# Pooling branch: the gate multiply moved from VectorE to ScalarE and GpSimd

### What is the reference?

```python
def multiscale_pool(u, pool_w, pool_scale):
    ...
    for g, w in enumerate(POOL_WINDOWS):          # (2, 4, 8, 16)
        ...
        outs.append(win / cnt - ug[:, :, g])
    m = jnp.stack(outs, axis=2)
    y = jnp.einsum('bsgc,gcd->bsgd', m, pool_w.astype(jnp.float32)).reshape(b, s, POOL_WIDTH)
    return (y * pool_scale.astype(jnp.float32)).astype(u.dtype)

def even_mixer(h, w_in, pool_w, pool_scale, w_out):
    ...
    pool = multiscale_pool(pu, pool_w, pool_scale) * jax.nn.silu(gb)
    return jnp.concatenate([att, pool], axis=-1) @ w_out
```

### Which lines change?

The product of the pool matrix leaves PSUM through ScalarE, which applies the channel scale and writes f32 into one of two buffers `ev` in SBUF. GpSimd multiplies that buffer onto the gate. VectorE no longer has the `gate` step between its sums. The wait of the pool matmul on `i_gb`, and so on the release of the PSUM bank, is now on ScalarE's copy. ScalarE takes the last copy before its first exponential of `attend`. GpSimd's load of `wo1`, its other loads and, for b = 1, its two memsets of `xb` come after the multiplies in its order.

```diff
+            ev = [Y[:, 2624:3136], Y[:, 3136:3648]]
...
                 def pools(b):
...
-                    def gate(q):
-                        g, c = pool_at[q]
-                        e.wait_ge(i_pmm, 16 * b + q + 1)
-                        e.wait_ge(i_act, 64 * b + 32 + 2 * q + 2)
-                        e.scalar_tensor_tensor(out=gbT[:, g, c * 512:(c + 1) * 512], in0=psf[2 + q % 2][:], scalar=pscale[:, g:g + 1],
-                                               in1=gbT[:, g, c * 512:(c + 1) * 512], op0=ALU.mult, op1=ALU.mult).then_inc(i_gb, 1)
...
-                        if q >= 1:
-                            gate(q - 1)
...
-                    gate(15)
...
                     loadw("wo0", b)
-                    e.wait_ge(i_mm, mm + 96)
-                    loadw("wo1", b)
+                    for q in range(16):
+
+                        g, c = pool_at[q]
+                        if q == 15:
+                            e.wait_ge(i_mm, mm + 96)
+                            loadw("wo1", b)
+                        e.wait_ge(i_gb, 16 * b + q + 1)
+                        x = gbT[:, g, c * 512:(c + 1) * 512]
+                        e.tensor_tensor(out=x, in0=ev[q % 2], in1=x, op=ALU.mult).then_inc(i_gp, 1)
...
+                    def pooled(q):
+
+                        e.wait_ge(i_pmm, 16 * b + q + 1)
+                        if q >= 2:
+                            e.wait_ge(i_gp, 16 * b + q - 1)
+                        e.activation(out=ev[q % 2], in_=psf[2 + q % 2][:], func=AF.Copy, scale=pscale[:, pool_at[q][0]:pool_at[q][0] + 1]).then_inc(i_gb, 1)
+
                     for q in range(16):
...
                         e.activation(out=gbT[:, g, c * 512:(c + 1) * 512], in_=bk, func=AF.Silu).then_inc(i_act, 1)
+                        if q:
+                            pooled(q - 1)
+                    pooled(15)
```

More of the change, by code:

```diff
@@ L189, in build @@
         n_g, n_sq, n_rt, n_rc, n_hb, n_tr, n_ht = [sem("n_" + k) for k in ("g", "sq", "rt", "rc", "hb", "tr", "ht")]
-        i_c, i_rs, i_cp, i_ms, i_mm, i_act, i_dve, i_rot, i_r2, i_rp, i_qk, i_lv, i_halo, i_pmm, i_gb, i_ch = [
-            sem("i_" + k) for k in ("c", "rs", "cp", "ms", "mm", "act", "dve", "rot", "r2", "rp", "qk", "lv", "halo", "pmm", "gb", "ch")]
+        i_c, i_rs, i_cp, i_gp, i_mm, i_act, i_dve, i_rot, i_r2, i_rp, i_qk, i_lv, i_halo, i_pmm, i_gb, i_ch = [
+            sem("i_" + k) for k in ("c", "rs", "cp", "gp", "mm", "act", "dve", "rot", "r2", "rp", "qk", "lv", "halo", "pmm", "gb", "ch")]
         w_ld = [sem(f"w_ld{i}") for i in range(3)]
@@ L563, in choose @@
                     if b == 0:
-                        e.wait_ge(i_ms, 1)
+                        e.wait_ge(p_pool, 1)
                     e.tensor_tensor(out=selall[:, :, :, 0:8].rearrange("p i h n -> p h i n"), in0=gm,
@@ L815, in attend @@
                         e.wait_ge(a_ri, 16 * b + hq + 1)
-                        if hq:
-                            e.wait_ge(a_ga, 16 * b + hq)
+                        e.wait_ge(*((a_ga, 16 * b + hq) if hq else (i_gp, 16 * (b + 1))))
                         e.tensor_tensor(out=ot, in0=psf[2 + hq % 2][:], in1=rinv, op=ALU.mult).then_inc(a_ot, 1)
@@ L956, in _ @@
                 loadw("k", 0)
-                e.memset(selall, 0.0).then_inc(i_ms, 1)
+                e.memset(selall, 0.0).then_inc(p_pool, 1)
                 e.dma_start(out=onesm, in_=cd["onesm"][:, :, :]).then_inc(a_cp, 16)
@@ L1341, in setup_act @@
                         e.wait_ge(p_dve, at["ca", q])
-                        e.wait_ge(p_pool, 2)
+                        e.wait_ge(p_pool, 3)
                         if q:
@@ L1369, in hq_sum @@
                         e.wait_ge(a_pv, oi + [n for n in range(NI) if 4 * items[n][0] + items[n][1] == hq][-1] + 1)
-                        if hq:
-                            e.wait_ge(a_ri, 16 * b + hq)
+                        e.wait_ge(*((a_ri, 16 * b + hq) if hq else (i_gp, 16 * (b + 1))))
                         e.activation(out=lns, in_=psf[4 + hq % 2][:], func=AF.Ln).then_inc(a_ln, 1)
```

### What does the profiler show before the change?

How to read it: one execution, slowest core, us unless ns; L and a number is a source line. 1 busy time by engine, 2 the same in 40 slices (tenths; PEclk the granted TensorE clock), 3 DMA queues, 4 the chain that set the end, 5 groups by cost and what they waited for, 6 DMA issues and landing times.

```text
span 1607.7 us, 24260 instructions; the slowest of 8 cores (1582.3 to 1607.7 us)
## 1 busy us (share of the span) xinstructions
PE 1385.0 (86%) x7106; PEld 680.1 (42%) x7248; DVE 880.4 (55%) x1287; ACT 759.2 (47%) x1447; POOL 576.7 (36%) x451
## 2 busy tenths in 40 slices
PE   4799787889899997869988898999867889998697
PEld 2344333444344443335554344554323445553243
DVE  2466475432232646748886964653376927652553
ACT  3525525877343364257775651234454631235543
POOL 0163001443463620021002543443543435552726
PEclk9999999999899999989999999999988999999999
DMA  7733105322585111040224659695119898883137
GB/s 207 143 51 60 27 1 102 111 65 68 164 282 105 27 27 27 1 81 1 86 93 152 222 158 205 150 245 134 27 27 271 291 187 192 198 178 73 27 126 267
DMA packets 141614, 195.20 MB, mean 121 GB/s; under 512 B 29120, under 2 KB 104656, under 8 KB 141264
## 3 DMA queue, kind: packets, MB, share of 16 engines
q1 hardware_dynamic: 94272, 157.29, 32.8%
q0 software_dynamic: 47216, 36.35, 16.0%
HBM read 164.93 MB, written 48.23 MB: 133 GB/s over the span
## 4 chain that ended last, share of the span: by engine, by line
PE 56%; DVE 16%; issue 9%; ACT 7%; DMA 6%; SPq 2%; POOL 2%; DVEq 1%; ACTq 0%; POOLq 0%; another core or an unknown queue 0%
PE psd L1046 8%; PE psd L1660 6%; PE psf L1660 6%; PE psd L1233 5%; PE psd L1769 5%; DVE hT L627 4%; PE psf L1046 4%; DVE Y L605 3%; PE psd L1705 2%; PE psd L1044 2%; PE psd L1755 2%; PE psd L1742 2%; DVE hb L772 2%; PE psd L1215 2%; PE psf L326 2%
## 5 line engine op out<-in xcount | busy, mean ns | idle before, releaser
L1046 PE MATMUL psd<-hT,wr 128*128 128x512 bf16 x830 | 196.7, 379 | 3.7 <-ACT Y L1313 2.2
L1215 PE MATMUL psd<-R,Vt 128*128 128x512 bf16 (+3 forms) x308 | 109.8, 356 | 31.7 <-ACT R L1387 29.3
L1387 ACT ACTIVATE R<-psd 128x512 bf16<-128x512 f32 (+3 forms) x214 | 112.3, 537 | 39.0 <-PE psd L1190 21.2
L997 POOL TENSOR_TENSOR gaT<-Y,gaT 128x512 bf16<-128x512 f32 x32 | 38.1, 1191 | 245.0 <-DVE Y L818 245.0
L1046 PEld LDWEIGHTS psd<-hT,wr 128*128 128x128 bf16 x848 | 82.5, 98 | 100.8 <-issue 5.0
L1660 PE MATMUL psd<-hT,wr 128*128 128x512 bf16 x495 | 121.0, 383 | 4.7 <-ACT Vt L336 1.9
L1660 PE MATMUL psf<-hT,wr 128*128 128x512 bf16 x499 | 120.3, 380 | 2.4 <-DVE gbT L1887 1.7
L388 ACT ACTIVATE qkT<-psd 128x1024 bf16<-128x1024 f32 x64 | 65.6, 1024 | 113.7 <-PE psd L1233 61.3
L408 POOL TENSOR_TENSOR Y<-Y 128x1024 f32<-128x1024 f32 x32 | 76.8, 2403 | 106.6 <-DVE Y L402 106.6
L1216 PE MATMUL psd<-R,onesb 128*128 128x512 bf16 (+3 forms) x317 | 112.8, 356 | 2.3 <-ACT R L1387 1.6
L968 POOL TENSOR_TENSOR qkT<-Y 32x512 bf16<-32x512 f32 x64 | 80.6, 1260 | 78.7 <-DVE Y L512 78.5
(11 more groups left out here) (232 smaller groups left out, 3017.3 us busy)
## 6 DMA issues: line engine op xcount, KB each, us to landing
out<-Y SPq DMA_DIRECT2D x32, 512.0 KB, 3.8
out<-qkT SPq DMA_DIRECT2D x32, 512.0 KB, 3.7
Y<-x SPq DMA_DIRECT2D x26, 512.0 KB, 5.9
wr<-e_w_in POOLq DMA_DIRECT2D x12, 1024.0 KB, 10.8
xb<-x SPq DMA_DIRECT2D x22, 512.0 KB, 4.3
Y<-blob_scratch SPq DMA_DIRECT2D x32, 320.0 KB, 5.7
qkT<-x SPq DMA_DIRECT2D x16, 512.0 KB, 6.2
R<-tab_scratch SPq DMA_DIRECT2D x32, 256.0 KB, 5.4
```

What stands on the lines that cost most here:

```text
L1046: ins = e.matmul(psf[4 + n % 3][:], lhsT=w[:, k, m * 128:(m + 1) * 128], rhs=hT[:, k, c * 512:(c + 1) * 512], start=(k == 0), stop=(k == 7))
L1215: e.matmul(psf[2 + hq % 2][:, off:512], lhsT=Vt[:, kt, h * 128:(h + 1) * 128], rhs=PT[n % 3][:, off:512], start=(kt == 0), stop=last)
L1387: e.activation(out=PT[n % 3][:, off:512], in_=(psf[0], psf[1], psf[6])[n % 3][:, off:512], func=AF.Exp, scale=scale).then_inc(a_p, 1)
```

### How fast was the old version?

| what | before |
|---|---|
| median of three runs | 1608.84 us |
| the profiled execution | 1609.71 us |
| its span on the slowest core (core 0) | 1607.7 us |
| busy PE / DVE / ACT / POOL over the span | 86% / 55% / 47% / 36% |
| pools of b = 0, 183 to 262 us: busy PE / DVE / ACT / POOL | 61.60 / 57.30 / 26.26 / 2.86 of 79 us |
| pools of b = 1, 610 to 687 us: busy PE / DVE / ACT / POOL | 62.80 / 57.30 / 24.36 / 0.00 of 77 us |

### Did it help?

New time over old: 0.9902, so faster.

The kernel became faster by about one per cent: 1591.32 us against 1608.67 us (medians), ratio 0.9902 with a 95% interval of 0.9876 to 0.9929. A time of a kernel is the median of all its runs unless said otherwise, while a ratio compares only runs in which no die was slowed at a lower clock, so the two can differ a little.

The account below looks back on a forecast made before the run. It took TensorE's 33.7 us wait for VectorE's sums as the bound and some 9 us as left under full contention; about 13 us of gain, with copies and memsets roughly cancelling, gave 1596 us, range 1581 to 1611 us.

Parts of the forecast that it names:

- a gain of 13 us: Whole kernel: part of GpSimd's multiplies falls into VectorE's idle time, so about 13 us are won, giving 1596 us.
- TensorE waits 33.7 us for VectorE: Pool matmul, both sequences: TensorE waits 25.8 + 7.9 us for VectorE's sums, about all the change can win.
- The gate step costs VectorE 1.5 us: VectorE's pool step: 0.80 us idle plus 0.75 us multiply go, 32 x 1.5 = 48 us of its order.
- If each multiply holds VectorE up for its whole length: Pools, GpSimd's multiply beside VectorE's sums: 1.23 of 1.5 us a step return, leaving some 9 us (32 x 0.3).
- The row behind this term: Profile rows: a 128x1024 VectorE operation from SBUF took 2.82 us beside GpSimd's multiply, one from PSUM 1.28 us.
- the bounds of 9 and 33.7 us: Gain in the pools: some 9 us if multiplies hold VectorE up fully, at most TensorE's whole 33.7 us wait.
- ScalarE's last copy costs about 1 us before each attention: End of each pool stage: ScalarE's last copy stands before the first exponential, about 1 us each.
- GpSimd's later memsets give about as much back: GpSimd's memsets, placed later by the change, give back an amount similar to the last copies' cost.
- The strongest way to no gain: Pools: multiplies stall VectorE 0.3 to 0.5 us a step beyond their length; the kernel takes 1609 to 1615 us.

### Why was the prediction right in its outcome and off in its sizes?

The prediction was 1596 us, a gain of 13 us; measured were 1591.3 us and, by the ratio, a gain of 15.8 us.

**The main cause.** The gain comes from the wait that left VectorE's order, not from the multiply that left VectorE. Before, VectorE stood after every step's sums until TensorE had made that step's pool product, and only then began the next sums; TensorE in turn waited for the sums. Neither could run ahead: a step took the longer of the two chains, and the slack of the two-token window could not be spent on the 16-token window. Over one round of the four windows the pool matmuls followed each other by 5.7, 4.9, 4.1 and 3.7 us before, and by 3.8, 4.0, 3.7 and 3.7 us once VectorE multiplied one step later. Other kernels show the cause. With the multiply kept on VectorE and only placed behind the next sums, the kernel took 1587.8 us, at least as fast as the change (ratio to before 0.9858 against 0.9902). With the multiply moved to GpSimd and the wait alone put back, it took 1616.3 us, 0.3% slower than before. The pool stages, taken to the first score tile, were 71 us before, 62.8 us after, 60 us with the multiply merely placed later, and 73 us with the wait put back. The multiply is not without weight: with the wait put back and GpSimd multiplying only 16 of the 512 columns, the stage took 63.8 / 64.9 us, 6 to 7 us less than before. With GpSimd's full multiply, though, the sums of the three longer windows lost 0.77 to 0.95 us a step to contention, more than the 0.75 us that had left VectorE.

**TensorE waits 33.7 us for VectorE, and that is about all there is to win.** Right. After the change the wait was 12.0 us, with the multiply placed later 7.8 us; by the ratios the kernels gained 15.8 and 22.9 us, both less than 33.7 us.

**The gate step costs VectorE 1.5 us, half wait and half multiply, and the change removes both.** Right as a sum (over the 32 steps VectorE idled 25.9 us there and multiplied for 24.0 us), but it priced the halves alike, and that is where the reasoning went wrong. Without the wait VectorE runs ahead, and then the multiply's 0.75 us costs a stage almost nothing: with the multiply on VectorE the stage was 60.0 us, and with it moved to GpSimd and cut to 16 columns, 59.5 us. The prediction did not see that the order alone would do.

**"If each multiply holds VectorE up for its whole length, 1.23 of the 1.5 us come back, and some 9 us are left."** This is the term that was mis-sized. The contention is real, but a multiply cost VectorE 0.5 us on average, not 1.23 us (its sums and the operation that forms `mt` took 47.2 us a stage against 39.2 us with 16-column multiplies). In that stage ten of the 16 multiplies cost such an operation about 0.8 us and six cost nothing. The stage lost only 3.3 us, 0.2 us a step, since most of it fell into time in which VectorE now waits for TensorE. With the wait put back it was dearer: at a granted clock of 0.974 to 0.976, full multiplies made the stage 7.9 us longer than 16-column ones (72.6 against 64.7 us), 0.5 us a step.

The row behind this term, an operation of 128x1024 with a mean of 2.82 us, was also read beside the wrong GpSimd line. What runs beside it there is an addition of 128x1024, not the multiply in the rows:

```profile
892.33 2.35 POOL L408 TENSOR_TENSOR Y<-Y 128x1024 f32<-128x1024 f32 x1 [2.90 <-DVE Y L402]
892.63 3.12 DVE L288 SCALAR_TENSOR_TENSOR qkT<-qkT,nst,R 128x1024 bf16<-128x1024 f32 x1
```

Operations of this line that were not held up took 1.27 to 1.29 us, so 1.84 us were lost to a GpSimd operation of 2.35 us. The trace of before thus already priced the contention below the whole length. The 13 us were a guess between the bounds of 9 and 33.7 us, and that it came within 3 us of the gain is partly luck.

**ScalarE's last copy costs about 1 us before each attention, and GpSimd's later memsets give about as much back.** Too low for the copy. The first exponential started 1.9 us later after the last but one pool matmul (4.19 against 2.29 us), and attention of the first sequence grew by 3.2 us, of which 1.4 us went when the copy was placed behind two exponentials; the other 1.8 us stay open. Holding back the memsets alone brought the last pool matmul of the second sequence 2.5 us forward and made no difference in time that can be measured; attention of the second sequence was 1.5 us shorter after the change.

**The strongest way to no gain, multiplies that stall VectorE for longer than their own length,** did not happen: a multiply of 1.19 us cost 0.5 us on average and at most 0.82 us.

### What carries over to other kernels?

Where an engine in fixed order waits for a product of its own last operand, first move the consuming step behind the next piece of work, and look at offloading it only afterwards: here the order was worth 11 us a stage and the offload cost 2 to 3 us of it. The move holds the product's PSUM bank a step longer; this kernel had two such banks. A consumer that waits between two producing steps locks both engines into the longer of each step, so that uneven steps cannot average out: here a round of four steps took 18.5 us instead of 15.2 us. Work that is handed to GpSimd beside VectorE operations with two SBUF operands has to be priced in VectorE's time too, here at 0.5 us for each multiply.

### What did the runs show of the hardware that was not expected?

A copy of 16 elements per partition on VectorE, 0.17 us elsewhere, took 3.55 us beside two GpSimd memsets: it ended at 692.45 us and the second memset at 692.41 us, so it was held until both were done, and the operation behind it with it (3.29 us instead of 0.69 us). The Trainium skill, page "SBUF — State Buffer", section "Who interferes with whom", says that such copies can enter a mode that contends with GpSimd, and that whichever of the two issues second fully blocks. The trace agrees on the first memset, which the copy followed by 0.05 us. That the copy also stood until the second memset was done, which started 1.69 us after it, does not follow from that rule.

VectorE operations with two SBUF operands did not lose the whole length of a GpSimd multiply beside them. Where the two met, in the changed kernel, a multiply of 1.15 to 1.46 us cost 0.75 to 0.82 us; with the wait put back it was up to 0.95 us. The same section of the Trainium skill says that an instruction of VectorE with two SBUF inputs contends with a GpSimd instruction that reads SBUF; the trace agrees in kind, 0.844 against 0.703 us a sum. The page "Perfetto Trace Analysis" of the Trainium skill, section "Optimizing Scalar/DVE Operations", warns that offloading between the two engines might not help; here it cost 2.8 / 2.5 us a stage, against the same kernel with the multiply left on VectorE and placed later.
